# One hybrid layer (state space, HGRN2, attention, RG-LRU, gated feed-forward) on one core: decay rows spread by transfers, last input rows scaled on ScalarE, one pair and three steps moved in the schedule

**Profile.** The page is one execution under the profiler, slowest core; times in us unless marked ns, Lnnn a source line. Parts: engine busy times, 40 slices in busy tenths (PEclk is TensorE's granted clock), DMA queues, the critical chain, the costliest instruction groups (busy, mean ns, idle before and its releaser), DMA issues.

```text
span 2694.3 us, 45642 instructions
## 1 busy us (share of the span) xinstructions
PE 2630.0 (98%) x19315; PEld 2566.3 (95%) x19315; DVE 1690.9 (63%) x2319; ACT 1107.3 (41%) x1533; POOL 361.7 (13%) x167
## 2 busy tenths in 40 slices
PE   8999999999999999999999999999999989999998
PEld 8999999998888999989999999999999989999998
DVE  5835444421122653388777777777777766888787
ACT  5334555444334632254444444343434344333333
POOL 3443222222222333300000000000000000000000
PEclk9999999999999999999999999999999999999999
DMA  7322222222222364224444444444444474656443
GB/s 228 81 68 78 69 74 71 71 78 60 66 59 72 117 185 121 81 70 141 140 140 141 140 140 140 141 140 141 140 141 141 142 272 147 237 189 224 165 167 106
DMA packets 417333, 345.05 MB, mean 128 GB/s; under 512 B 15424, under 2 KB 395564, under 8 KB 416556
## 3 DMA queue, kind: packets, MB, share of 16 engines
q1 hardware_dynamic: 400500, 328.83, 40.3%
q10 hardware_dynamic: 16632, 13.31, 1.6%
HBM read 275.54 MB, written 66.58 MB: 127 GB/s over the span
## 4 chain that ended last, share of the span: by engine, by line
PE 53%; DVE 2%; DMA 1%; issue 1%; ACT 0%; SPq 0%; DVEq 0%; ACTq 0%
PE pair L761 53%; DMA f_raw<-in_w_down_dram 1%; DVE f_lo L1705 0%; DVE gx_hi L1705 0%; DVE s_buf L1705 0%; PE pair L1161 0%; DVE xq L1713 0%; DVE gx_th L1705 0%; DMA out_dram<-y_tok 0%; DVE xq L1705 0%; DVE glu_t L1705 0%; ACT f_hi L1179 0%; DVE acc L1705 0%; DVE glu_lo L1705 0%; DVE f_raw L1705 0%
## 5 line engine op out<-in xcount | busy, mean ns | idle before, releaser
L761 PE MATMUL pair<-gx_lo,f_hi 128*128 128x288 f32 x2520 | 545.2, 298 | 8.4 <-ACT pre L1179 4.4
L761 PE MATMUL pair<-gx_hi,f_hi 128*128 128x288 f32 x2424 | 520.3, 295 | 0.0
L1179 ACT ACTIVATE f_hi<-f_raw 128x1024 fp32r<-128x1024 f32 (+5 forms) x328 | 292.9, 894 | 531.8 <-PE pair L761 526.5
L761 PE MATMUL pair<-h_hi,w_hi 128*128 128x288 f32 x2208 | 489.2, 301 | 7.2 <-DVE h_lo L1705 2.7
L761 PE MATMUL pair<-h_hi,w_lo 128*128 128x288 f32 x2208 | 478.7, 296 | 0.0
L761 PE MATMUL pair<-h_lo,w_hi 128*128 128x288 f32 x2208 | 478.5, 296 | 0.0
L713 POOL TENSOR_TENSOR w_lo<-raw,w_hi 128x1024 fp32r<-128x1024 f32 x138 | 343.4, 2491 | 774.1 <-ACT w_hi L1179 773.4
L761 PEld LDWEIGHTS pair<-gx_lo,f_hi 128*128 128x128 f32 x2520 | 418.1, 189 | 9.0 <-ACT pre L1179 4.7
L761 PE MATMUL pair<-gx_lo,f_lo 128*128 128x288 f32 x1424 | 421.2, 296 | 0.0
L761 PEld LDWEIGHTS pair<-gx_hi,f_hi 128*128 128x128 f32 x2424 | 398.6, 188 | 0.0
L761 PE MATMUL pair<-dx_hi,f_hi 128*128 128x288 f32 x1232 | 367.7, 298 | 14.0 <-DVE f_lo L1705 9.1
(11 more groups left out here) (226 smaller groups left out, 2985.8 us busy)
## 6 DMA issues: line engine op xcount, KB each, us to landing
raw<-in_w_in_dram SPq DMA_DIRECT2D x52, 1024.0 KB, 5.7
f_raw<-in_w_gate_dram SPq DMA_DIRECT2D x44, 1024.0 KB, 5.7
f_raw<-in_w_up_dram SPq DMA_DIRECT2D x44, 1024.0 KB, 9.4
glu_spill<-glu_hi SPq DMA_DIRECT2D x22, 1008.0 KB, 3.8
glu_spill<-glu_lo SPq DMA_DIRECT2D x22, 1008.0 KB, 3.8
dx_hi<-glu_spill SPq DMA_DIRECT2D x22, 1008.0 KB, 7.1
dx_lo<-glu_spill SPq DMA_DIRECT2D x22, 1008.0 KB, 9.1
f_raw<-in_w_down_dram SPq DMA_DIRECT2D x28, 640.0 KB, 6.4
```

What stands on the lines that cost most here:

```text
L761: return nc.tensor.matmul(out, lhsT, rhs, start=start, stop=stop, **kw)
L1179: return nc.scalar.activation(out, in_, f, **kw)
```

**Timings so far.**

- median of 3 runs: 2698.66 us (2696.8 to 2702.49)
- the profiled execution's own time: 2696.0 us
- its span from the first to the last instruction: 2694.3 us
- TensorE matmul / weight load busy: 2630.0 us / 2566.3 us
- VectorE / ScalarE / GpSimd busy: 1690.9 / 1107.3 / 361.7 us
- mean granted TensorE clock: 0.994 of full

**Reference program.**

```
h = rms_norm(x) * ln1
parts = split(h @ w_in)                       # 2048 x 6672
# state space heads: 8 heads, chunked recurrence, one decay per token and head
cum = cumsum(dt * A)                          # per chunk, (tokens, 8 heads)
att[t, s] = (C_t . B_s) * exp(cum[t] - cum[s])   for s <= t
o_t = sum_s att[t, s] v_s + (C_t * exp(cum[t])) @ S_before
# HGRN2, forgetting attention and RG-LRU mixers in the same way, each 512 wide
x = x + concat(mixers) @ w_out                # 2048 x 2048
h2 = rms_norm(x) * ln2
x = x + (silu(h2 @ w_gate) * (h2 @ w_up)) @ w_down   # 2048 x 5632, 5632 x 2048
```

**Patch.**

1. The cumulated decays (`small_cum`, 8 rows of 576) are stored to DRAM by ScalarE's queue in the second `small` stage, ahead of its two operations there. In stage 0 of each state space unit the same queue loads four rows, each spread over 128 partitions (`load_rows`), to `sd_row`. TensorE's sixteen broadcasting matmuls and ScalarE's eight copies go. ScalarE and VectorE wait for the rows and, instead of the copy, for the previous head's output `sd_o`.
2. The last 64 input rows are scaled in place by ScalarE (one operation of 64 x 2048, before `hi_half(0, 0)`), and TensorE transposes them instead of multiplying by a diagonal. `reciprocals` waits for `rms_made` before its first operation.
3. `load_w_out(N1 + 3)` stands after the first two of the eight residual transfers instead of behind them.
4. ScalarE takes the first bank of unit 1 (`evacuate_unit(1, 0)`) at step 8, ahead of `hi_of(10)`, instead of at step 9.
5. `load_pair(5)` is issued one unit later, behind the weights of down-projection unit t = 3.
6. `FIRST[18]` is 29 instead of 30: unit t = 29 has three pairs, and the last unit three.

```diff
-FIRST = (0, 0, 1, 2, 4, 6, 9, 10, 11, 12, 13, 15, 18, 19, 20, 21, 22, 24, 30, 30, 30, 30)
+FIRST = (0, 0, 1, 2, 4, 6, 9, 10, 11, 12, 13, 15, 18, 19, 20, 21, 22, 24, 29, 30, 30, 30)
...
+        sd_row = [at(208896 + i * 2304, f"sd_row{i}", [P, TOK]) for i in range(4)]
...
+        cum_dram = nc.dram_tensor("cum_rows", [8, TOK], F32, kind="Internal").ap()
...
             for q in range(4):
+                if q == 1:
+                    load_w_out(N1 + 3)
                 for t in range(2):
...
-            load_w_out(N1 + 3)
...
-                if u == UG:
-                    load_pair(4)
-                    load_pair(5)
+                if u in (UG, UG + 1):
+                    load_pair(4 + u - UG)
...
-                pe.wait_ge(S["diag_made"], c + 1)
+                if c < 4:
+                    pe.wait_ge(S["diag_made"], c + 1)
+                else:
+                    pe.wait_ge(S["rows_scaled"], 1)
...
-                        m = mm(bank[:, r * n:(r + 1) * n], xtok[0:n, c, k * P:(k + 1) * P], diag[0:n, c, 0:n])
+                        rows, to = xtok[0:n, c, k * P:(k + 1) * P], bank[:, r * n:(r + 1) * n]
+                        m = mm(to, rows, diag[0:n, c, 0:n]) if c < 4 else pe.transpose(to, rows, ident[0:n, 0:n])
...
-                    if hh < 3:
-                        if s == 4:
-                            pe.wait_ge(S["sd_state"], g + 1)
-                        else:
-                            pe.wait_ge(S["sd_bc_copied"], 4 * g + hh + 1)
-                        h = 4 * g + hh + 1
-                        row = ident[64:72, 64 + h:65 + h].to_broadcast([8, P])
-                        mm(pair[2][:, 0:512], row, small_cum[64:72, 0:512])
-                        mm(pair[2][:, 512:TOK], row, small_cum[64:72, 512:TOK]).then_inc(S["sd_bc_psum"], 1)
...
+            n = CHUNKS[4][1]
+            act.wait_ge(S["diag_made"], 4)
+            own.mark(fn(xtok[0:n, 4, :], xtok[0:n, 4, :], ACT.Copy, scale=rstd_tok[0:n, 4:5]), "rows_scaled")
             hi_half(0, 0)
...
                     act.wait_ge(S["sm_arg_ready"], 1)
+                    act.dma_start(cum_dram, small_cum[64:72, :]).then_inc(S["cum_stored"], 16)
...
+            def load_rows(g):
+                if g == 0:
+                    act.wait_ge(S["cum_stored"], 16)
+                else:
+                    act.wait_ge(S["sd_attd"], 4)
+                for i in range(4):
+                    act.dma_start(sd_row[i][:, :], cum_dram[4 * g + i:4 * g + i + 1, :].to_broadcast([P, TOK])
+                                  ).then_inc(S["row_loaded"], 16)
...
-                    act.wait_ge(S["sd_bc_psum"], i + 1)
-                    if i > 4 * g:
-                        act.wait_ge(S["sd_attd"], i)
-                    own.mark(fn(sd_bc, pair[2][:, 0:TOK], ACT.Copy), "sd_bc_copied")
-                    fn(sd_cd, sd_bc, ACT.Exp)
+                    act.wait_ge(S["row_loaded"], 64 * (g + 1))
+                    if i > 0:
+
+                        act.wait_ge(S["sd_o"], i)
+                    fn(sd_cd, sd_row[s - 4][:, :], ACT.Exp)
...
-                if s == 9:
+                if s == 8:
 
                     evacuate_unit(1, 0)
...
-                dve.wait_ge(S["x_squared"], c1)
+                dve.wait_ge(S["rms_made"], c1)
                 own.step(ts(var_tok[:, c], ss_tok[:, c], 1.0 / D, EPS, ALU.mult, ALU.add))
-                dve.wait_ge(S["rms_made"], c1)
...
-                    dve.wait_ge(S["sd_bc_copied"], i + 1)
+                    dve.wait_ge(S["row_loaded"], 64 * (g + 1))
+                    if i > 0:
+                        dve.wait_ge(S["sd_o"], i)
```

More of the change, by code:

```diff
@@ L499, in hybrid_layer @@
         y_done y_stored
-        sd_conv sd_silu sd_tr sd_btok sd_vx sd_cb_psum sd_cbm sd_kv sd_state sd_bc_psum sd_bc_copied sd_argd sd_expd sd_attd
+        sd_conv sd_silu sd_tr sd_btok sd_vx sd_cb_psum sd_cbm sd_kv sd_state cum_stored row_loaded sd_argd sd_expd sd_attd
         sd_o sd_yv sd_sqd sd_stat sd_rstd sd_out
@@ L1318, in ssd @@
                     unit_starts(u)
+                    load_rows(g)
                     act.dma_start(sd_s[:, 4, :].rearrange("n (h v) -> n h v", h=4),
@@ L1730, in reciprocals @@
                 own.step(tt(rms_tok[:, c], rstd_tok[:, c], var_tok[:, c], ALU.mult))
-                for k in range(c0, c1):
+                for k in range(c0, min(c1, 4)):
                     n = CHUNKS[k][1]
```

6 lines of the change are left out of this document (3 added, 3 removed).

**Predicted.** TensorE, busy 98% of the span, was taken as the bound. The terms summed to -19.8 us, from 2696.0 to 2676.2 for the profiled execution; the median, 2.7 us above, was forecast at 2678.9, range 2672 to 2689.

**Effect.** New time over old: 0.9912, so faster.

The changed kernel takes 2676.38 us (median of 4 runs, 2674.49 to 2677.48) where the kernel before takes 2700.18 us beside it on the same chip (4 runs, 2696.80 to 2702.49). The ratio is 0.9912, with a 95% interval of 0.9896 to 0.9928. The prediction was 2678.9. The profiled execution took 2675.89 us with a span of 2674.2; the prediction had 2674.5 for the span. The prediction's median was 2.5 us too high, although its sum was not: it took the kernel before's median to lie 2.7 us above its profiled execution and carried that over, and the changed kernel's median lies 0.5 us above its own.

A forecast was written before the change was run, and what follows sets the result against it.

The forecast's parts named there:

- The rows by transfers: State space heads: eight TensorE broadcasts of 1.22 us each go, all taken as gained; -9.8 us, lower end -7.
- the wait of the third head: TensorE's two waits, 2.1 us in all, for VectorE's gating shrink by about 0.85 us each; -1.7, between 0 and -2.1.
- The open point of the wait: VectorE's 1.98 us multiplication may be lengthened by GpSimd's `w_lo` beside it; by the lock rule 0 instead of -1.7 us.
- rival (b): Heads: VectorE's gating stays late, so the 1.7 us are not gained; 2680.6 us, chance 0.1.
- rival (d): Row transfers are slow, so engines wait in stages 4 and 5 once a group; 2704 at 53 us a group, chance 0.03.
- Behind them stands the next `hi_half` ... nothing.: Stage 0: ScalarE's four row-load issues, 2.4 us, delay `hi_half` and GpSimd's `lo_half`, needed 13 to 19 us later; cost nothing.
- The store: Storing the sums ahead of ScalarE's copy at 100.44, for which TensorE already waits, costs one issue; +0.4 us.
- The last rows: Start of the kernel: transposes replace 16 two-record matmuls, so the first `h_hi` starts earlier; -0.8 us, between 0 and -1.7.
- The output projection: Block N1 + 3 lands some 10 us earlier, removing TensorE's 2.1 us wait for GpSimd; -2.0, between 0 and -2.1.
- step 8: Unit 1: ScalarE's earlier copy saves a 4.4 us wait, but the sixth product still waits for VectorE; 0, up to -4.4.
- pair 5: Down projection: weights of t = 3 land 6 us earlier, removing TensorE's stall and half clock; -4.6, between 0 and -5.
- unit 29: Down projection: a pair's visit moves from t = 37 to t = 29, partly into a 4.8 us gap; -1.3, between +0.5 and -2.8.

The follow-up runs named there:

- u_last: The changed kernel with only the last input rows multiplied by the diagonal on TensorE again; 2678.28 us.
- before2: The kernel before, without any change, profiled once more; 2699.69 us, span 2698.0.
- u_rows: The changed kernel with only the row transfers undone: TensorE broadcasts the rows again, ScalarE copies them, nothing is stored or loaded; 2688.22 us.

**Why the prediction was right, and where it was right by luck.**

**The rows by transfers and the wait of the third head.** Predicted -9.8 and -1.7, together -11.5, measured together -11.7 between the first transposes of group 0 and the wait behind the heads. The 11.8 us of undoing are the whole part, with the loss of the next paragraph in it, so that they agree with the 11.7 is partly chance. The split was a little off: the two waits fell from 2.1 to 0.9 us, by 1.2, and that leaves 10.5 for the broadcasts, which is nearer to the busy time (10.3) than to the distance (9.8). The open point of the wait was GpSimd beside the gating. VectorE's gating still took 1.99 us in the changed kernel (at 172.39), but it was no longer late, so rival (b) falls. The long operation agrees with the lock that the Trainium skill describes (SBUF — State Buffer, Who interferes with whom): GpSimd's subtraction ran beside it in both kernels, at 174.37 and 171.09. The term of 0 that was worked out from the lock did not come true. A row transfer took 3.8 to 4.5 us (medians of the runs) from issue to landing, against an estimate of 3.4 us for a group and a margin of over 40 us; rival (d) had nothing for it.

**"Behind them stands the next `hi_half` ... nothing."** This is the step that failed. The four issues took 2.03 us (2.4 estimated), and TensorE did not wait for the low part itself, as argued. But the low part met VectorE's convolutions at another place and made them later by 1.5 us, and TensorE waits for these. The prediction followed the issues to the next engine and not to the engine that shares something with it. The term was +1.5 us, not 0. The 1.9 us of the table are this and the 0.4 us that half the clock cost the five decay transposes in that execution.

**The store.** Predicted +0.4, measured 0: the 0.31 us issue at 98.72 ran beside ScalarE's own operations ahead of the copy (98.70 to 99.75). The copy started 1.07 us behind the first of these, and 1.08 us in the kernel before, and the gap stayed at 2.53 us.

**The last rows.** -0.7 at the first product, predicted -0.8, and still -0.7 at the decay transposes; the 16 transposes took 1.16 us, not 2.0. `u_last`, whose clock fell in other places, moved the decay transposes by 0.3 us and the next ones by 0.5 us only, so the term is not settled.

**The output projection, step 8, pair 5, unit 29.** Predicted -2.0, 0, -4.6, -1.3; measured -2.5 in the profile and 2.1 by undoing, 1.2 of it at equal clock; 0; -4.1 in the profile, 3.6 by undoing in the timeline and 6.3 by the medians; -1.5 in the profile, and by undoing 0.8 to 1.5 in the timeline and 2.1 by the medians. Pair 5's part was argued from 6 us by bytes, and it was 3.7 us; the answer hardly changed because TensorE needed only 3. Moved back by the 13.8 us between the two requests, VectorE got the weights at 2193.9 where it had got them at 2197.88; the prediction had 2192 for an ordered queue and 2195 for pair 5 taking its share from behind, and it came out between them. By the Trainium skill (DMA: Bandwidth & Descriptors, Two DMAs through the same engine are not ordered) nothing orders transfers over the engines, and the traces agree: 2.06 MB in 3.7 us would be 557 GB/s, more than the 392 GB/s of the earlier trace rows, so the bytes of pair 5 did not all pass ahead of the weights in the one kernel and all behind them in the other. In which of the two they mixed is not shown.

**What no step had.** The +1.4 us in t = 10 and the -1.5 us ahead of the output projection need not come from the change: `before2` has the gap, and the second is one stretch of half clock behind the same gap of 1.51 us, there at 825 us in the first profile of the kernel before and absent at 815 us in that of the changed one. The -1.5 us at the end are in part one issue of the output transfers (1.75 us against 0.83). From the last transposes to the end it is 9.2 and 8.7 us in the two profiles of the kernel before and 7.4 to 7.7 us in all eleven others, so this gain does go with the change; no single undone part brought it back, and its cause is open. Since these and the failed step cancel, the agreement of the span to 0.3 us is luck, and it holds against the shorter of the two executions of the kernel before only. Term by term the prediction was good to about 1.5 us.

**What to carry to other kernels.**

A broadcast on an engine that never waits costs its whole length, and a transfer asked for tens of microseconds ahead does it for the price of its issues. Place the issues by what the delayed engine's follower collides with: here 2 us of issues in a queue with no deadline cost 1.5 us through GpSimd and VectorE. A gain upstream of a wait that another engine sets is not a gain, so look for that wait first; and of terms below 1.5 us the time alone says nothing, while the start of one instruction in the timeline does.

**What the hardware showed beside this.**

- The same gap of TensorE is followed by half the clock in one execution and not in the next. Behind the gap of 2.53 us at 101 us it was half in 10 of 12 traces without work in the gap, behind that of 1.51 us at 812 to 826 us in 7 of 13 and behind that of 2.71 us at 937 to 952 us in 7 of 12, and these were the same seven. A stretch of 3.4 us at a granted 0.50 loses 1.7 us where TensorE does not wait anyway; behind the gap at 101 us it lasted 6.8 us in `before2`, `u_rows` and `u_last`. By this estimate two or three such gaps are as large as the spread of the runs of one kernel (3.0 us for the changed one).
- The distance from the start of the feed-forward to the sixth product took two values only, 50.9 and 52.0 us. It was 52.0 in the four traces that had half the clock behind the wait at the start of the feed-forward, and 50.9 in the others.
- Beside a GpSimd subtraction of 2.7 to 2.9 us, two VectorE copies of three columns took 3.92 us instead of 0.24, and three multiply-adds of 580 columns 4.55 us instead of 2.54.
